# A transformer step on one core: cache signs, turned queries, head values and the first norm waited for in other places

**Profile.** One profiled execution on the slowest core, in us unless ns is written; L12 is line 12 of the kernel. 1 busy time (PEld: TensorE's weight loads), 2 busy tenths in 40 slices (PEclk: granted clock), 3 DMA queues, 4 the chain that ended last, 5 costly groups with the idle time before them and its releaser, 6 DMA issues. The chain is left out here.

```text
span 3104.6 us, 59083 instructions
## 1 busy us (share of the span) xinstructions
PE 3002.1 (97%) x23912; PEld 2660.2 (86%) x23912; DVE 1706.2 (55%) x2904; ACT 1348.9 (43%) x2734; POOL 584.2 (19%) x882
## 2 busy tenths in 40 slices
PE   8999999999999999999899999999999999999997
PEld 8999989788888778898778788887788889899997
DVE  5445443544574463565565645746756745656444
ACT  4435444432544433543444445444545434554333
POOL 1001002312621510511411403304013201010000
PEclk9999999999999999999999999999999999999999
DMA  6445457644664654733654644525455424665443
GB/s 170 126 129 174 155 175 222 197 151 130 217 192 146 223 181 133 228 120 108 204 173 153 209 138 144 160 79 191 160 171 172 133 90 137 207 207 167 128 126 122
DMA packets 504493, 500.51 MB, mean 161 GB/s; under 512 B 29096, under 2 KB 402112, under 8 KB 504208
## 3 DMA queue, kind: packets, MB, share of 16 engines
q1 hardware_dynamic: 475968, 406.36, 42.1%
q0 software_dynamic: 28256, 90.39, 9.4%
HBM read 443.16 MB, written 54.47 MB: 160 GB/s over the span
## 5 line engine op out<-in xcount | busy, mean ns | idle before, releaser
L244 DVE TENSOR_TENSOR wlo<-raw,whi 128x512 fp32r<-128x512 f32 x1140 | 820.1, 722 | 899.3 <-ACT whi L236 897.5
L236 ACT ACTIVATE whi<-raw 128x512 fp32r<-128x512 f32 x1140 | 712.7, 628 | 602.5 <-PE ps L280 336.0
L280 PE MATMUL ps<-xnhi,whi 128*128 128x384 f32 x2688 | 927.3, 345 | 3.3 <-DVE xnlo L557 2.0
L280 PE MATMUL ps<-xnhi,wlo 128*128 128x384 f32 x2688 | 901.8, 335 | 0.0
L280 PE MATMUL ps<-xnlo,whi 128*128 128x384 f32 x2688 | 901.0, 335 | 0.0
L280 PEld LDWEIGHTS ps<-xnhi,whi 128*128 128x128 f32 x2688 | 506.3, 188 | 29.5 <-issue 16.7
L280 PEld LDWEIGHTS ps<-xnlo,whi 128*128 128x128 f32 x2688 | 506.7, 188 | 3.0 <-issue 2.4
L280 PEld LDWEIGHTS ps<-xnhi,wlo 128*128 128x128 f32 x2688 | 505.9, 188 | 0.0
L290 PE MATMUL ps<-whi,hidhi 128*128 128x512 f32 x936 | 384.7, 411 | 22.3 <-DVE yb L604 8.7
L290 PE MATMUL ps<-whi,hidlo 128*128 128x512 f32 x936 | 368.4, 394 | 0.0
L290 PE MATMUL ps<-wlo,hidhi 128*128 128x512 f32 x936 | 368.0, 393 | 0.0
(11 more groups left out here) (312 smaller groups left out, 3388.8 us busy)
## 6 DMA issues: line engine op xcount, KB each, us to landing
raw<-in_ffn_w_in_dram SPq DMA_DIRECT2D x528, 256.0 KB, 3.0
raw<-in_ffn_w_out_dram SPq DMA_DIRECT2D x264, 256.0 KB, 2.9
raw<-in_w_in_dram SPq DMA_DIRECT2D x252, 256.0 KB, 3.0
xt<-h_scratch SPq DMA_DIRECT2D x42, 512.0 KB, 5.5
att<-in_cache_att_k_dram POOLq DMA_DIRECT2D x64, 256.0 KB, 4.7
att<-in_cache_att_v_dram POOLq DMA_DIRECT2D x64, 256.0 KB, 3.4
rw<-zr_scratch POOLq DMA_DIRECT2D x51, 256.0 KB, 7.0
raw<-in_w_out_dram SPq DMA_DIRECT2D x48, 256.0 KB, 3.0
```

The source lines that it names most:

```text
L236: act.activation(B["whi"][:, slot], B["raw"][:, slot], ACT.Copy).then_inc(E["whi"], 1)
L244: dve.tensor_tensor(B["wlo"][:, slot], B["raw"][:, slot], B["whi"][:, slot].bitcast(F32), ALU.subtract).then_inc(E["wlo"], 1)
L280: ins = pe.matmul(ps[:, bank, 0:BT], B["w" + wt][:, n % RING, i * P:(i + 1) * P], x(xt, i), start=first and i == 0 and (wt, xt) == passes[ ...
```

**Starting point.**

| | before |
|---|---|
| time, median of 3 runs (lowest to highest) | 3103.61 us (3100.3 to 3108.04) |
| profiled execution: its time; its span in the profile | 3106.42 us; 3104.6 us |
| TensorE (PE) busy | 3002.1 us, 97% |
| TensorE weight loads (PEld) | 2660.2 us, 86% |
| VectorE (DVE) busy | 1706.2 us, 55% |
| ScalarE (ACT) busy | 1348.9 us, 43% |
| GpSimd (POOL) busy | 584.2 us, 19% |
| granted TensorE clock, mean (1 is full speed) | 0.989 |
| data moved | 500.51 MB, mean 161 GB/s |

**Task.**

```python
h = x + 0.5 * rms(swiglu(rms(x, g1), w_in1, w_out1), p1)         # F1, inner width 2816
z = rms(h, g_mix) @ w_in                                         # IP, 5376 columns: q | k | v | rwkv | gates
A = diff_attention(z)     # 4 heads, two softmax maps, rotary q and k, 64-token chunk mask;
                          # the samples attend to 1024 cached keys and values each
B = rwkv7(z)              # 8 heads of 64, state update token by token
m = sigmoid(gA) * (A @ w_o_att) + sigmoid(gB) * (B @ w_o_rwkv)   # OP
h = h + rms(m @ w_out, p_mix)
y = h + 0.5 * rms(swiglu(rms(h, g2), w_in2, w_out2), p2)         # F2
# outputs: y, the rotated keys and the values, the rwkv states, the last projected rows
```

**Change tried.**

- `att_dve`: the wait for the four loads of the cache part (`z_c`: pick, sign, queries, keys) and the two sign products move behind two of the three yields of the step "Z".
- IP: turned queries and keys go through three parts of `gt` (512 columns each) instead of two, with three semaphores `qst0` to `qst2` of two stores a block each.
- Attention: the load of a head's values has a semaphore of its own (`att_lv`), for which TensorE waits ahead of the product with the values; keys and queries stay on `att_ld`, waited for ahead of the scores.
- Timetable: a block's first load step ("LD0") costs 4 instead of 2, a step "ST" of the recurrence 2.5 instead of 1; the dense steps of IP next to rotations and flips have room 0.5 instead of 1. The places of all steps of attention and the recurrence are worked out from these numbers.
- Start: VectorE squares and sums the second tile of x (ScalarE did all three); the identity is loaded after the first tile of x, then the other two tiles, then the gains; the transpose of the gains stands behind TensorE's wait for the second tile. Some semaphores are merged into `set`.

```diff
@@ dense_act (IP)
-                        if ri >= 2:
-                            act.wait_ge(E["qst%d" % (ri % 2)], 16 * (ri // 2))
+                        if ri >= 3:
+                            act.wait_ge(E["qst%d" % (ri % 3)], 16 * (ri // 3))
...
-                        act.activation(B["gt"][:, ri % 2 * 512:ri % 2 * 512 + 512], ps[:, bk.at[("q", ri)], :], ACT.Copy).then_inc(E["qkev"], 1)
+                        act.activation(B["gt"][:, ri % 3 * 512:ri % 3 * 512 + 512], ps[:, bk.at[("q", ri)], :], ACT.Copy).then_inc(E["qkev"], 1)
@@ norm_sp (first block)
-                for tl in range(NT):
+                for tl in range(NT if k else 1):
                     sp.dma_start(B["xt"][:, tl], residual(t, kind, NT * blk + tl)).then_inc(E["xin%d" % tl], 16)
+                if k == 0:
+                    sp.dma_start(B["ident"][:, :], t["c_ident"]).then_inc(E["ident_in"], 16)
@@ norm_act
-                    square(B["xt"][:, tl, hf * 512:(hf + 1) * 512], tl, hf)
-                    squares += 1
+                    if k or tl != 1:
+                        square(B["xt"][:, tl, hf * 512:(hf + 1) * 512], tl, hf)
+                        squares += 1
@@ norm_pool
-            pool.wait_ge(E["squared"], 6 * rounds + (2 * tl + 2 if what == "pre" else 4 + tl))
+            if rounds == 0:
+                if tl == 1:
+                    pool.wait_ge(E["set"], 6)
+                else:
+                    pool.wait_ge(E["squared"], 2 + tl)
+            else:
+                pool.wait_ge(E["squared"], 6 * rounds - 2 + (2 * tl + 2 if what == "pre" else 4 + tl))
@@ att_pe
-            yield "LD"
-            pe.wait_ge(E["att_ld%d" % (heads % 2)], 48 * (heads // 2 + 1))
+            yield "LD" if h else "LD0"
+            pe.wait_ge(E["att_ld%d" % (heads % 2)], 32 * (heads // 2 + 1))
...
+        if first:
+            pe.wait_ge(E["att_lv%d" % buf], 16 * (heads // 2 + 1))
         for i, (a, e) in enumerate(order):
             pe.wait_ge(E["att_tev"], chunks_before(n) + i + 1)
@@ att_dve
     dve.memset(Z["awT"][:, :, 64:80], 0.0).then_inc(E["z_set"], 1)
+    yield "Z"
+    yield "Z"
     dve.wait_ge(E["z_c"], 64)
     own.do(dve.tensor_tensor(st[:, 40:41], Z["sign"][:, 1:2], neg_lam, ALU.mult))
     own.do(dve.tensor_tensor(st[:, 41:42], st[:, 40:41], Z["sign"][:, 0:1], ALU.add))
     dve.wait_ge(E["z_set"], 2)
-    yield "Z"
-    yield "Z"
     yield "Z"
@@ att_pool
-        pool.dma_start(V["v"][buf][:, 0:nk], ...).then_inc(E["att_ld%d" % buf], 16)
+        pool.dma_start(V["v"][buf][:, 0:nk], ...).then_inc(E["att_lv%d" % buf], 16)
@@ init_sp
+    for tl in range(1, NT):
+        sp.dma_start(B["xt"][:, tl], residual(t, "F1", tl)).then_inc(E["xin%d" % tl], 16)
     for i, name in enumerate(("ffn1_pre_g", "mix_pre_g", "ffn2_pre_g")):
         sp.dma_start(B["tmp"][8 * i:8 * i + 8, 0:P], ...).then_inc(E["c_in"], 16)
-    sp.dma_start(B["ident"][:, :], t["c_ident"]).then_inc(E["ident_in"], 16)
@@ init_dve
+    dve.wait_ge(E["set"], 4)
+    dve.wait_ge(E["xin1"], 16)
+    for hf in TWO:
+        half = slice(hf * 512, hf * 512 + 512)
+        dve.tensor_tensor_reduce(out=B["gB"][:, half], in0=B["xt"][:, 1, half], in1=B["xt"][:, 1, half], scale=1.0, scalar=0.0, op0=ALU.mult, op1=ALU.add,
+                                 accum_out=small[:, 32 + hf:33 + hf]).then_inc(E["set"], 1)
@@ timetable
-RW_COST = {"LD": 3, "ML": 2, ..., "C4": 1.5}
-ATT_COST = {"LD": 2, "T": 1.5}
+RW_COST = {"LD": 3, "ML": 2, ..., "C4": 1.5, "ST": 2.5}
+ATT_COST = {"LD0": 4, "LD": 2, "T": 1.5}
...
+        if kind == "IP":
+            for s in ROPE_AT:
+                room[start[k] + 16 + s] = room[start[k] + 24 + s] = 0.5
```

More of the change, by code:

```diff
@@ L477, in dense_act @@
                             if i == 4:
-                                for slot in range(2):
-                                    act.wait_ge(E["qst%d" % slot], 16 * 3 * (ii + 1))
+                                for slot in range(3):
+                                    act.wait_ge(E["qst%d" % slot], 16 * 2 * (ii + 1))
                             if gi >= 4:
@@ L710, in dense_sp @@
                         dst = t["kT" if XP[i - 1] == "ak" else "qT"].rearrange("(h p) t -> p h t", p=P)[:, :, tile * P:(tile + 1) * P]
-                        sp.dma_start(dst, B["gt"][:, ri % 2 * 512:ri % 2 * 512 + 512].rearrange("p (h t) -> p h t", h=HEADS)).then_inc(E["qst%d" % (ri % 2)], 16)
+                        sp.dma_start(dst, B["gt"][:, ri % 3 * 512:ri % 3 * 512 + 512].rearrange("p (h t) -> p h t", h=HEADS)).then_inc(E["qst%d" % (ri % 3)], 16)
                     if s == steps - 1 and Z_STORED[i]:
@@ L969, in gained @@
             dve.wait_ge(E["gain_in"], 16 * (posts + 1))
-            dve.wait_ge(E["squared"], 6 * (posts + pres) + 3 * hf + tl + 1)
+            dve.wait_ge(E["squared"], 6 * (posts + pres) - 2 + 3 * hf + tl + 1)
             dve.tensor_tensor(y, y, B["gB"][:, hf * 512:(hf + 1) * 512], ALU.mult).then_inc(E["scaled"], 1)
@@ L2106, in new_values @@
         pool.dma_start(Z["vnew"], t["new_v_sample"][b * NQ:(b + 1) * NQ, :]).then_inc(E["z_vn"], 16)
-    for i in TWO:
-        pool.wait_ge(E["qst%d" % i], 16 * 3)
+    for i in range(3):
+        pool.wait_ge(E["qst%d" % i], 16 * 2)
     pool.dma_start(Z["pick"], t["c_pick"]).then_inc(E["z_c"], 16)
@@ L2158, in load_head @@
         pool.dma_start(V["q"][buf][:, 0:nt * P], t["qT"][h * P:(h + 1) * P, c0:c0 + nt * P]).then_inc(E["att_ld%d" % buf], 16)
-        pool.dma_start(V["v"][buf][:, 0:nk], t["new_v_prompt"].rearrange("(k p) c -> p k c", p=P)[:, 0:nk, h * P:(h + 1) * P]).then_inc(E["att_ld%d" % buf], 16)
+        pool.dma_start(V["v"][buf][:, 0:nk], t["new_v_prompt"].rearrange("(k p) c -> p k c", p=P)[:, 0:nk, h * P:(h + 1) * P]).then_inc(E["att_lv%d" % buf], 16)
     pool.wait_ge(E["att_st0"], 16)
@@ L2165, in att_pool @@
             if h == 0:
-                for i in TWO:
-                    pool.wait_ge(E["qst%d" % i], 16 * 3 * (blk + 1))
+                for i in range(3):
+                    pool.wait_ge(E["qst%d" % i], 16 * 2 * (blk + 1))
                 for i in range(6):
@@ L2212, in init_dve, with vector_gains @@
     dve.memset(B["gt"][0:1, 1024:1024 + P], 1.0).then_inc(E["set"], 1)
+    dve.wait_ge(E["set"], 4)
[4 more added lines that the diff above has]
+                                 accum_out=small[:, 32 + hf:33 + hf]).then_inc(E["set"], 1)
+def vector_gains(dve, B, E):
     dve.wait_ge(E["vec_mm"], 1)
-    dve.tensor_copy(B["vec"][:, :], ps[:, 7, 0:24]).then_inc(E["vec_in"], 1)
+    dve.tensor_copy(B["vec"][:, :], B["ps"][:, 7, 0:24]).then_inc(E["vec_in"], 1)
     dve.wait_ge(E["vec_in"], 1)
-    dve.wait_ge(E["set"], 4)
 def init_pe(pe, B, E):
@@ L2221, in init_pe @@
     pe.wait_ge(E["ident_in"], 16)
-    pe.wait_ge(E["c_in"], 16 * 3)
-    pe.transpose(ps[:, 7, 0:24], B["tmp"][0:24, 0:P], B["ident"][0:24, 0:24]).then_inc(E["vec_mm"], 1)
     for kks in (range(6), range(6, KT)):
@@ L2228, in init_pe @@
                 pe.wait_ge(E["vec_in"], 1)
+            elif tl == 1:
+                pe.wait_ge(E["c_in"], 16 * 3)
+                pe.transpose(ps[:, 7, 0:24], B["tmp"][0:24, 0:P], B["ident"][0:24, 0:24]).then_inc(E["vec_mm"], 1)
             for kk in kks:
@@ L2260, in late_pe @@
     yield
-    pe.wait_ge(E["set"], 4)
-    pe.wait_ge(E["lam_s"], 3)
+    pe.wait_ge(E["set"], 10)
     pe.matmul(B["ps"][:, 6, 0:1], B["gt"][0:1, 1024:1024 + P], B["gt"][0:1, 517:518], start=True, stop=True).then_inc(E["lam_mm"], 1)
     yield
-    pe.wait_ge(E["lam_in"], 1)
-    pe.wait_ge(E["mask_in"], 1)
+    pe.wait_ge(E["set"], 11)
     yield
@@ L2272, in late_act @@
     yield
-    act.wait_ge(E["lam_s"], 2)
+    act.wait_ge(E["set"], 9)
     act.activation(B["gt"][0:1, 514:516], B["gt"][0:1, 512:514], ACT.Exp).then_inc(E["lam_e"], 1)
@@ L2277, in late_act @@
     yield
-    act.wait_ge(E["lam_in"], 1)
-    act.wait_ge(E["mask_in"], 1)
+    act.wait_ge(E["set"], 11)
     yield
@@ L2286, in late_dve @@
     dve.wait_ge(E["late_in"], 16 * LATE_LOADS)
-    dve.tensor_copy(B["maskb"][:, :], gt[0:1, 768:768 + P + 64]).then_inc(E["mask_in"], 1)
+    dve.tensor_copy(B["maskb"][:, :], gt[0:1, 768:768 + P + 64]).then_inc(E["set"], 1)
     own.do(dve.tensor_scalar(B["subB"][:, :], B["subB"][:, :], 1.0 - LAM_INIT, None, ALU.mult))
@@ L2290, in late_dve @@
         dve.tensor_tensor_reduce(out=gt[0:1, 256 + 128 * i:320 + 128 * i], in0=gt[0:1, 256 + 128 * i:320 + 128 * i], in1=gt[0:1, 320 + 128 * i:384 + 128 * i],
-                                 scale=1.0, scalar=0.0, op0=ALU.mult, op1=ALU.add, accum_out=gt[0:1, 512 + i:513 + i]).then_inc(E["lam_s"], 1)
+                                 scale=1.0, scalar=0.0, op0=ALU.mult, op1=ALU.add, accum_out=gt[0:1, 512 + i:513 + i]).then_inc(E["set"], 1)
     yield
@@ L2295, in late_dve @@
     own.do(dve.tensor_tensor(gt[0:1, 516:517], gt[0:1, 515:516], gt[0:1, 514:515], ALU.subtract))
-    dve.tensor_scalar(gt[0:1, 517:518], gt[0:1, 516:517], -LAM_INIT, None, ALU.add).then_inc(E["lam_s"], 1)
```

(14 more changed lines are left out.)

**Outcome.** About level: a run takes 0.16% less time than it did.

| | before | after |
|---|---|---|
| time, median of 20 runs each (lowest to highest) | 3104.63 us (3092.65 to 3110.54) | 3099.47 us (3094.41 to 3102.51) |
| ratio to before, 95% interval | | 0.9984 [0.9976, 0.9991] |
| profiled execution: its time; its span | 3106.42; 3104.6 us | 3094.41; 3092.6 us |
| TensorE (PE) busy | 3002.1 us | 3002.9 us |
| granted TensorE clock, mean of the profiled execution | 0.989 | 0.991 |

The change makes the kernel 0.16% faster, some 5 us (2.8 to 7.5 by the interval): less than the 9.3 us that 0.3% would be, and a third of the 16 us forecast. The profiled execution after is the fastest of its 20 runs, so the 12 us between the two spans overstate the difference; what a trace is good for here is the list of waits, which comes back from kernel to kernel.

The account below looks back on a forecast made before the run. TensorE was taken to bound the kernel, busy 3002.1 of 3104.6 us. Gains of 21 us less 5 given back took 3104 to 3088 us, range 3073 to 3102.

Parts of the forecast that it names:

- 5 given back by the timetable's shifted steps: Attention and recurrence: new step costs shift later steps against the dense work, so absent waits appear; 5 us given back.
- The first load of a block gets four steps instead of two: Attention: TensorE's 11.2 us in three waits for head values, one per block; 8 gained, together with separate waiting for values.
- Values on their own semaphore: Attention: values waited for only before the unit's last product, keys and queries alone earlier; part of the same 8 us.
- Signs, 5 us, and 2 us of clock: Cache signs: TensorE's 6.0 us wait put two steps later, 5 gained; clock of 0.94 over 60 us there, 2 gained.
- Three buffers for turned queries and keys, 4 us: Gates' tanh: TensorE waits 6.9 us; a third buffer gives a store eight steps instead of four to land; 4 gained.
- The state load, 2 us by the wider step: Recurrence: TensorE waits 3.3 us for the state load; a wider step in the timetable takes 2.
- The start, 0 us: Kernel start: the 8.0 us identity wait runs beside the first block's norm, which waits for x's third tile; 0 gained.

**Why the prediction was wrong.**

It said 3088 us, 16 us faster: 21 us of waits taken away, 5 given back by the timetable's shifted steps. The kernel came to 0.9984 of its old time, 5 us faster.

The main cause: the new timetable numbers take back 5 to 10 of the 15 us that the other edits gain. The same edits with the timetable's old numbers ran at 0.9951 [0.9937, 0.9966] of the kernel before, and at 0.9950 [0.9933, 0.9966] with the identity's load put back as well; with the new numbers they ran at 0.9984 [0.9976, 0.9991] and 0.9965 [0.9953, 0.9977]. The second pair's intervals overlap, and that pair alone does not exclude a price of nothing; the first pair's do not touch.

So the term that failed is what the timetable's numbers bring. The sum counted them as a gain twice, 2 us for the state load and a share of 8 us for a block's first load, and took back 5 us for the waits that shifted steps make. Measured, they gain nothing beside the edits and cost 5 to 10 us net. That shifted steps cost something was forecast rightly. That the edits alone gain 15 us, next to the 16 forecast, is chance: the 16 hold the numbers' gains and their price.

How they cost is known in part. The kernel's own timetable function, run with both sets of numbers, puts 616 of the 681 steps of attention and recurrence at another dense step. TensorE then waits elsewhere: with the edits and the old numbers it waits 8.5 us on the sums of the feed-forward stage, 7.2 on queries, 6.5 on the merging of the gates and 4.0 on state loads; with the new numbers these are 0.3 us or are gone, except 0.5 on the merging, and instead the softmax (2.9 to 8.1 us), the recurrence (1.3 to 4.7 on one line, 0 to 4.0 for GpSimd on another) and the projection (7.7 to 10.6) are waited for.

But these exchanges about cancel. TensorE's idle time was 93.3 us with the old numbers and 89.7 with the new in the profiled executions, and 88.5 and 90.1 with the identity behind the tiles of x. Its busy time was 3002.6 and 3002.9 us, and 3002.3 and 3004.2, although the mean granted clock was higher with the new numbers in both pairs (0.989 and 0.991, 0.989 and 0.990). By estimate 0.001 to 0.002 of 3000 us should have made it 3 to 6 us shorter. So what these traces show of a price is in TensorE's busy time, not in its waits. The clock over all runs accounts for little of it: its mean was 0.9900 with the old numbers and 0.9896 with the new, and 0.9893 and 0.9904 in the second pair. Which instructions take longer, and why, stays open. Single executions scatter by about as much: in the first pair the one with the new numbers was the shorter, 3092.6 against 3095.9 us.

No single number carries the loss. With the edits in, the kernel ran at 1.0003 of the kernel before with the first load step (4 instead of 2) as the only new number, at 1.0001 with the state step (2.5 instead of 1) as well, at 1.0030 with the state step and the room (0.5 beside rotations) without the first load step, and at 0.9984 with all three. The old set was the best of the five; that the resulting places as a whole decide is argued from this, not shown.

The steps one by one:

- *The first load of a block gets four steps instead of two, worth 8 of 11.2 us.* This step failed in its reasoning. The timetable adds a step's cost before it looks up the step's place, so a dearer load step moves the load itself later, and the scores behind it come one step of cost 1 later, as before. By that function the first load and the first scores of the three blocks stood at dense steps 457 and 458, 543 and 545, 708 and 710; now at 459 and 460, 546 and 548, 713 and 715. The distances are 1, 2 and 2 in both. With the larger load step as the only new number TensorE waited 10.3 us on the queries, more than the 7.2 us without it. With the state step of 2.5 added, attention's places are the same and the wait is gone, as it is in the whole change: GpSimd then issues the second block's first load 8.2 us before TensorE needs it instead of 2.7, since three products of the recurrence no longer stand in front. All 11.2 us went, but by the recurrence's places, not by the lead that was counted on.
- *Values on their own semaphore.* Part of the same 8 us. With the old timetable numbers the wait's pieces of 1.5 and 3.0 us went (the first and the third of three); the longest, 6.8 us, became a wait of 7.0 us on the queries, which are issued 0.5 us ahead of the values. Worth some 4 us of the trace's 11.2, not 8 (5 with the identity's load put back as well, where 6.1 us are left).
- *Signs, 5 us, and 2 us of clock.* The wait of 6.0 us went, and the window around it is at full clock. With this wait moved alone the kernel gained 3.4 us (0.3 to 6.5): the size is near, but the 2 us of clock were not seen in the whole, where the mean granted clock was 0.9877 over 11 runs against 0.9884 over 23 of the kernel before.
- *Three buffers for turned queries and keys, 4 us.* Right by the trace: the waits on the tanh fell from 6.9 to 3.5 us with the old timetable numbers. But the new numbers bring them to 3.6 us without the third buffer too.
- *The state load, 2 us by the wider step.* Its waits of 3.3 us went, but two other waits of the recurrence grew: its line L1281 (once L1272) from 1.3 to 4.7 us, and L1099 (once L1090) now waits 4.0 us for GpSimd.
- *The sum as a sum.* The edits and the numbers were added up as if they took different waits away. They take the same ones: the numbers alone cut the wait on the values from 11.2 to 2.0 us and that on the tanh from 6.9 to 3.6, and the kernel was at 1.0004 [0.9994, 1.0014]. New waits took back part of that (idle time went from 102.5 to 97.0 us), and what was left did not show in the time. Beside the edits the same cut is worth less, as the edits have made most of it already; that this is why the numbers cost more there is argued, not shown.
- *The start, 0 us.* It lost 1.8 us. That the third tile of x ends the norm there was seen; that the identity now stands in front of it was noted and counted as nothing, and it landed 1.65 us later. With the identity behind the tiles the first dense product came at 14.56 us instead of 16.02 (14.20 before).

**What to carry to other kernels.**

Where a timetable places all side work, changing one cost in it is a change of the whole schedule: measure it apart from the edits beside it, and expect the removed waits to come back elsewhere. Judge it by the time of many runs and not by the list of waits: here idle time in the traces fell from 93.3 to 89.7 us, and by the runs the kernel was 10 us slower. Before counting on "more lead" from a larger cost, work out the places of both ends, the load and its reader; here the cost moved both, and what stood ahead of the load in GpSimd's queue made it late or early. When two edits of one change take away the same wait, count it once.

**What the runs showed of the hardware.**

A small VectorE instruction can last until the GpSimd instruction beside it ends. In the changed kernel the longest new wait, 6.1 us at 2160.9, is on a chain of the softmax on VectorE. Its timeline, VectorE:

```profile
2156.21 1.68 DVE L2072 TENSOR_TENSOR as<-as 128x2 f32<-128x2 f32 x1
2157.92 0.17 DVE L2073 RECIPROCAL as<-as 128x2 f32<-128x2 f32 x1
2158.13 1.09 DVE L2074 SCALAR_TENSOR_TENSOR as<-as,small 128x1 f32<-128x1 f32 x1
2159.25 1.57 DVE L2083 SCALAR_TENSOR_TENSOR att<-att,as 128x256 f32<-128x256 f32 x1
```

and GpSimd in the same microseconds:

```profile
2156.59 1.27 POOL L1609 TENSOR_TENSOR rw<-rw 128x512 f32<-128x512 f32 x1
2157.94 1.26 POOL L1610 TENSOR_TENSOR rw<-rw 128x512 f32<-128x512 f32 x1
2159.28 1.26 POOL L1611 TENSOR_TENSOR rw<-rw 128x512 f32<-128x512 f32 x1
```

The product of 128x2 elements takes 1.68 us (another took 0.16 us at 2152.40) and ends at 2157.89, 0.03 us after GpSimd's instruction (2157.86); the one at 2158.13 takes 1.09 us for 128x1 (the median of its line's 32 is 0.22) and ends at 2159.22, 0.02 us after the next (2159.20). The reciprocal, which has one input, starts 0.02 us before a GpSimd instruction and takes 0.17 us. The Trainium skill, page "SBUF — State Buffer", section "SBUF: two separate sides", says that VectorE instructions with two inputs in SBUF and GpSimd instructions that read SBUF lock each other out of a shared pair of ports for a whole instruction. The trace agrees in where both products end; why the first of them lasts as long, though by the profile it starts 0.38 us ahead of the GpSimd instruction, stays open.

With the edits and the timetable's old numbers TensorE has a wait of 6.1 us some 15 us earlier (it ends at 2145.74), for the sums of the feed-forward stage (L604), beside GpSimd products of the same line of the recurrence: other VectorE work stood there, and the wait was as long.
